# A two-layer trunk: mLSTM input by pairs of tiles with folded gate weights, and expert groups whose wide member runs ahead

## The edit

- The block weights of q, k and v are multiplied into the gate weights early in the kernel (`spread_gates`, `fold_gates`), during the first modulation products. The gates then are two products a tile, of x_c and x_m, where there were three, of q, k and v; v is made in one layout only.
- x_m, convolution and q, k, v run in pairs of tiles, q, k, v three pairs behind x_m.
- The gate arithmetic after the last pair is interleaved with the first head's scores and the four z tiles of its chunk; the two diagonals of `diag_m` have a buffer each.
- In each expert group the rounds of the wide member stand at places given by `WIDE_AFTER`, earlier than those of the narrow ones. Its last outputs are turned and scattered, and in the first group the second group's tokens gathered, as `Extra` pieces between narrow units, one PSUM bank each. The wide member has two buffers of hidden values (`ehw`) where it had one.
- The end runs by halves (128 tokens): the last sum, its square on ScalarE, its product with the gate, and the last addition.

```diff
...
+AHEAD = 3
+
+
...
+WIDE_AFTER = [[1, 4, 6, 9, 11, 14, 16], [1, 3, 5, 6, 8, 10, 11]]
+BASE = HALF * 3
+
+Unit = namedtuple("Unit", "member round wide fill fills silu turn down downs")
+Extra = namedtuple("Extra", "kind at half fill")
 
 
 def plan_groups():
 
-    fill = turn = down = 0
-    plans = []
-    for places in GROUPS:
-        units = []
-        for r in range(EJ):
-            for i in [1, 0] + list(range(2, len(places))):
+    fill = silu = turn = down = 0
+    plans, extras = [], []
+    for g, places in enumerate(GROUPS):
+        narrow = [(i, r) for r in range(EJ) for i in range(1, len(places))]
+        order = []
+        for count, unit in enumerate(narrow):
+            order += [(0, r) for r, after in enumerate(WIDE_AFTER[g]) if after == count] + [unit]
+        wide_end = order.index((0, EJ - 1)) + 2
+        later = {wide_end + 1: [("turn", st, half) for st in range(TT) for half in range(2)]}
+        for t in range(TT):
+            later[wide_end + 2 + t] = [("spread", t, half) for half in range(2)]
+        if g == 0:
+            later[len(order)] = [("gather", k, 0) for k in range(KT // 2)]
+            later[len(order) + 1] = [("gather", k, 0) for k in range(KT // 2, KT)] + [("near", i, 0) for i in range(KT // 2)]
+        units, more = [], {}
+        for s in range(len(order) + 2):
+            if s < len(order):
+                i, r = order[s]
                 wide = i == 0
-                units.append(Unit(i, r, wide, fill, STEP if wide else 1, turn, down, STEP if wide else 1))
+                units.append(Unit(i, r, wide, fill, STEP if wide else 1, silu, turn, down, STEP if wide else 1))
                 fill += units[-1].fills
+                silu += units[-1].fills
                 down += units[-1].downs
                 turn += 0 if wide else 1
+            more[s] = []
+            for kind, at, half in later.get(s, []):
+                more[s].append(Extra(kind, at, half, fill))
+                fill += 1
         plans.append(units)
-    return plans
-
-
-UNITS = plan_groups()
+        extras.append(more)
+    return plans, extras
+
+
+UNITS, EXTRAS = plan_groups()
...
+        fold = area(4 * 3 * IT * 2 * MH, after_acc + 3 * P).rearrange("p (o k n) -> p o k n", o=4, n=2 * MH)
+        spreads = area(4 * P).rearrange("p (o g i) -> p o g i", o=4, i=4)
...
-            for j in range(4):
-                act.wait_ge(conv_ready, j + 1)
-                for t in range(4 * j, 4 * j + 4):
+            for p in range(IT // 2):
+                act.wait_ge(conv_ready, p + 1)
+                for t in range(2 * p, 2 * p + 2):
                     ins = act.activation(xc[:, t], xc[:, t], ACT.Silu, bias=conv_b(t))
                 ins.then_inc(xc_ready, 1)
...
+            def spread_gates(pair):
+
+                if pair:
+                    pe.wait_ge(fold_taken, 2)
+                else:
+                    pe.wait_ge(spreads_ready, 1)
+                    pe.wait_ge(tables_ready, 1)
+                for i in range(2):
+                    o = 2 * pair + i
+                    pe.matmul(ps[:, 4 + i, 0:3 * IT * 2 * MH], spreads[:, o].rearrange("p g i -> p (g i)"),
+                              w_gates.rearrange("p k n -> p (k n)"), start=True, stop=True).then_inc(spread_full, 1)
+
...
             for j in range(2, EARLY):
+                spread_gates(j - 2)
                 mod_product(0, j, j)
...
-            def mlstm_in(j):
+            def mlstm_in(j, g):
                 i = chunk("mlstm_in", j * WC)
                 w = slot_up(i % SLOTS)
-                for g in range(2):
-                    b = bank()
-                    for c in range(2):
-                        ins = up_tile(b[:, c * S:(c + 1) * S], w, 2 * g + c)
-                    ins.then_inc(u_full, 1)
-
-            for j in range(4):
-                mlstm_in(j)
-
-
-            def gate_products(t):
-                pe.wait_ge(u_free, FILLS["qkv"] + 2 * (t + 1))
-                if t == 0:
+                b = bank()
+                for c in range(2):
+                    ins = up_tile(b[:, c * S:(c + 1) * S], w, 2 * g + c)
+                ins.then_inc(u_full, 1)
+
+            def qkv_pair(p):
+
+                pe.wait_ge(xc_ready, p + 1)
+                if p == 0:
                     pe.wait_ge(small_loaded, 16 * 2)
                     pe.wait_ge(t_free, 5)
-
-                for m, src in enumerate((xm[:, t, PAD:PAD + S], k_in[:, t], vT2[:, t % 2])):
-                    ins = pe.matmul(ps[32 * m:32 * m + 2 * MH, 4 + m, 0:S], w_gates[:, m * IT + t, :], src,
-                                    start=(t == 0), stop=(t == IT - 1))
-                ins.then_inc(gates_full, 1)
-
-            for t in range(IT):
-                pe.wait_ge(xc_ready, t // 4 + 1)
-                pe.wait_ge(bd_ready, t + 1)
-                blocks = bd[:, t % 2]
-                xt = xm[:, t, PAD:PAD + S]
-                b = bank()
-                pe.matmul(b[:, 0:S], blocks[:, 2], xt, start=True, stop=True)
-                pe.matmul(b[:, S:S + P], xt[:, 0:P], blocks[:, 2], start=True, stop=True)
-                pe.matmul(b[:, S + P:2 * S], xt[:, P:S], blocks[:, 2], start=True, stop=True).then_inc(u_full, 1)
-                b = bank()
-                pe.matmul(b[:, 0:S], blocks[:, 0], xc[:, t], start=True, stop=True)
-                pe.matmul(b[:, S:2 * S], blocks[:, 1], xc[:, t], start=True, stop=True).then_inc(u_full, 1)
-                if t:
-                    gate_products(t - 1)
-            gate_products(IT - 1)
-
...
+                values, queries, pair_keys = [bank() for _ in range(3)]
+                for i in range(2):
+                    t = 2 * p + i
+                    pe.wait_ge(bd_ready, t + 1)
+                    blocks = bd[:, t % BDS]
+                    xt = xm[:, t, PAD:PAD + S]
+                    for q in range(TT):
+                        v_ins = pe.matmul(values[:, i * S + q * P:i * S + (q + 1) * P], xt[:, q * P:(q + 1) * P], blocks[:, 2],
+                                          start=True, stop=True)
+                    q_ins = pe.matmul(queries[:, i * S:(i + 1) * S], blocks[:, 0], xc[:, t], start=True, stop=True)
+                    k_ins = pe.matmul(pair_keys[:, i * S:(i + 1) * S], blocks[:, 1], xc[:, t], start=True, stop=True)
+                    if i:
+                        v_ins.then_inc(u_full, 1)
+                        q_ins.then_inc(u_full, 1)
+                        k_ins.then_inc(u_full, 1)
+                    for m, src in enumerate((xc[:, t], xt)):
+                        ins = pe.matmul(ps[32 * m:32 * m + 2 * MH, 4 + m, 0:S], w_gates[:, 2 * m * IT + t, :], src,
+                                        start=(t == 0), stop=(t == IT - 1))
+                    ins.then_inc(bd_read, 1)
+
+            for p in range(IT // 2 + AHEAD):
+                if p < IT // 2:
+                    mlstm_in(p // 2, p % 2)
+                if p >= AHEAD:
+                    qkv_pair(p - AHEAD)
 
...
+            m_scores(0)
+            scored = u.n
+            w = slot_up(chunk("mlstm_in", 4 * WC) % SLOTS)
+            z_banks = []
+
+            def z_tile(c):
+
+                if c % 2 == 0:
+                    z_banks.append(bank())
+                ins = up_tile(z_banks[-1][:, c % 2 * S:(c % 2 + 1) * S], w, c)
+                if c % 2:
+                    ins.then_inc(u_full, 1)
+
+            pe.wait_ge(gates_T_ready, 1)
+            for t in range(TT):
+                ins = pe.matmul(ps[:, 7, t * 2 * MH:(t + 1) * 2 * MH], gates_T[:, t * P:(t + 1) * P], eight[:], start=True, stop=True)
+            ins.then_inc(gates_full, 1)
+            z_tile(0)
+            pe.wait_ge(logf_ready, 1)
+            pe.matmul(ps[:, 6, 0:MH], tri[:], logf[:, 0], start=True, stop=True)
+            pe.matmul(ps[:, 6, MH:2 * MH], ones[:], logf[:, 0], start=True, stop=False)
+            pe.matmul(ps[:, 6, MH:2 * MH], tri[:], logf[:, 1], start=False, stop=True).then_inc(cum_full, 1)
+            z_tile(1)
+            for t in range(TT):
+                pe.wait_ge(diag_ready, 3 + t)
+                pe.matmul(ps[:, 4 + t], ones[:], diag_m[:, t], start=True, stop=True).then_inc(cum_full, 1)
+            for c in range(2, WC // P):
+                z_tile(c)
+            m_values(0, scored)
+            for h in range(1, MH):
                 m_scores(h)
                 scored = u.n
-                mlstm_in(4 + h)
-                if h:
-                    m_turn(h - 1)
+                for g in range(2):
+                    mlstm_in(4 + h, g)
+                m_turn(h - 1)
                 m_values(h, scored)
             m_turn(MH - 1)
             broadcast_gate(5)
...
-                def turn_wide_output():
-                    pe.wait_ge(mulled, units[-1].fill + units[-1].fills)
-                    pe.wait_ge(group_x, KT * 2)
-                    last = [v for v in units if v.wide][-1]
-                    pe.wait_ge(added, last.down + last.downs)
```

(198 more changed lines are left out.)

123 lines of the change are left out of this document (47 added, 76 removed).

## The program it belongs to

```python
def mlstm_layer(h, w_in, conv_w, conv_b, w_q, w_k, w_v, w_gate, b_gate, skip, norm_g, w_out):
    x_m, z = jnp.split(h @ w_in, 2, axis=-1)          # 2048 wide each
    xp = jnp.pad(x_m, ((0, 0), (MLSTM_CONV - 1, 0), (0, 0)))
    conv = sum(xp[:, j:j + S] * conv_w[j] for j in range(MLSTM_CONV)) + conv_b
    x_c = jax.nn.silu(conv)
    def headwise(t, w):
        return jnp.einsum('bsgi,gio->bsgo', t.reshape(B, S, -1, QKV_BLOCK), w).reshape(B, S, MLSTM_INNER)
    q = headwise(x_c, w_q)
    k = headwise(x_c, w_k)
    v = headwise(x_m, w_v)
    gates = (jnp.concatenate([q, k, v], axis=-1) @ w_gate + b_gate).astype(jnp.float32)
    i_pre, f_pre = gates[..., :NH], gates[..., NH:]
    hh = mlstm_cell(q, k, v, i_pre, f_pre)            # reshaped to 4 heads of 512
    hh = head_layernorm(hh, norm_g.reshape(NH, DH)).reshape(B, S, MLSTM_INNER)
    out = (hh + skip * x_c) * jax.nn.silu(z)
    return out @ w_out

def moe_swiglu(h, w_router, b_router, w_gate, w_up, w_down):
    t = h.reshape(B * S, D)
    ...                                               # softmax, top 2 of 8, weights scaled to sum 1
    for e in range(N_EXPERTS):                        # 3 matrices of 1024 x 3584 each
        y = y + combine[:, e:e + 1] * swiglu(t, w_gate[e], w_up[e], w_down[e])

    # around each: x = x + mod * rmsnorm(y, g), with h = modulate(rmsnorm(x, g), shift, scale)
```

## Baseline

| | |
|---|---|
| median of three | 1737.97 us (1736.64 to 1738.95) |
| profiled execution | 1734.87 us, its span 1733.1 us |
| TensorE matmul busy | 1513.4 us, 87% |
| VectorE busy | 469.1 us, 27% |
| ScalarE busy | 152.9 us, 9% |
| transfers | 483.58 MB, mean 279 GB/s |
| granted TensorE clock, mean | 0.935 |
| chain that ended last | PE 68%, DMA 14%, DVE 7%, issue 5% |

### Profiler output for the unedited kernel

One profiled execution on the slowest core, in us unless ns is written; L12 is line 12 of the kernel. 1 busy time (PEld: TensorE's weight loads), 2 busy tenths in 40 slices (PEclk: granted clock), 3 DMA queues, 4 the chain that ended last, 5 costly groups with the idle time before them and its releaser, 6 DMA issues.

```text
span 1733.1 us, 21515 instructions
## 1 busy us (share of the span) xinstructions
PE 1513.4 (87%) x9424; PEld 1098.9 (63%) x9424; DVE 469.1 (27%) x1027; ACT 152.9 (9%) x380; POOL 36.7 (2%) x83
## 2 busy tenths in 40 slices
PE   4996879999988898788869998988988899888986
PEld 3854367884476577334327867756756488677874
DVE  1567227350146534213111111111111311111113
ACT  1005110000101111011000000000000000000000
POOL 1000000000000100000000000000000000000000
PEclk8996989999989899898989999999999999899998
DMA  9993119868422010274997999999999879999992
GB/s 338 386 392 136 49 50 367 312 216 306 163 107 106 1 49 0 79 260 148 398 392 288 395 393 393 395 394 393 394 395 397 324 295 392 394 394 393 393 396 86
DMA packets 205816, 483.58 MB, mean 279 GB/s; under 512 B 4226, under 2 KB 6683, under 8 KB 205699
## 3 DMA queue, kind: packets, MB, share of 16 engines
q1 hardware_dynamic: 205090, 481.46, 74.4%
q10 hardware_dynamic: 608, 0.47, 0.1%
HBM read 480.86 MB, written 1.05 MB: 278 GB/s over the span
## 4 chain that ended last, share of the span: by engine, by line
PE 68%; DMA 14%; DVE 7%; issue 5%; SPq 4%; ACT 1%; POOL 1%; DVEq 0%; ACTq 0%; POOLq 0%
PE ps L1070 19%; PE ps L1502 11%; DMA ring<-in_moe_w_gate 10%; PE ps L1057 8%; PE ps L1560 6%; PE ps L1518 5%; PE ps L1349 3%; SPq L540 3%; DMA ring<-in_moe_w_down 2%; PE ps L1102 2%; PE ps L1570 1%; PE ps L1463 1%; PE ps L1525 1%; DMA ring<-in_mod_w 1%; SPq L537 1%
## 5 line engine op out<-in xcount | busy, mean ns | idle before, releaser
L1070 PE MATMUL ps<-hT,ring 128*128 128x256 f32 x1472 | 328.8, 385 | 11.1 <-DVE hT L1822 9.3
L1070 PEld LDWEIGHTS ps<-hT,ring 128*128 128x128 f32 x1472 | 282.5, 193 | 53.9 <-DVE hT L1822 10.2
L1502 PE MATMUL ps<-arena,ring 128*128 128x208 f32 (+1 forms) x1792 | 294.1, 326 | 2.3 <-DMA ring<-in_moe_w_gate 2.3
L1502 PEld LDWEIGHTS ps<-arena,ring 128*128 128x128 f32 x1792 | 291.1, 190 | 5.0 <-DMA ring<-in_moe_w_gate 4.6
L1518 PE MATMUL ps<-ring,arena 128*32 128x256 f32 x1792 | 122.5, 432 | 62.4 <-issue 62.4
L1057 PE MATMUL ps<-ring,arena 128*128 128x512 f32 x368 | 161.3, 600 | 1.9 <-DVE arena L1952 1.9
L1560 PE MATMUL ps<-arena,ring 128*128 128x208 f32 (+1 forms) x896 | 149.3, 327 | 1.7 <-DMA ring<-in_moe_w_down 1.7
L1560 PEld LDWEIGHTS ps<-arena,ring 128*128 128x128 f32 x896 | 145.2, 190 | 2.8 <-DMA ring<-in_moe_w_down 2.0
L1518 PEld LDWEIGHTS ps<-ring,arena 128*32 128x32 f32 x1792 | 66.9, 124 | 117.8 <-issue 90.0
L1057 PEld LDWEIGHTS ps<-ring,arena 128*128 128x128 f32 x368 | 70.9, 193 | 91.9 <-issue 89.8
L1788 DVE SCALAR_TENSOR_TENSOR arena<-ring,cond,arena 128x512 f32<-128x512 f32 x140 | 105.2, 752 | 5.0
(11 more groups left out here) (314 smaller groups left out, 1069.3 us busy)
## 6 DMA issues: line engine op xcount, KB each, us to landing
ring<-in_moe_w_gate SPq DMA_DIRECT2D x56, 2048.0 KB, 19.5
ring<-in_moe_w_up SPq DMA_DIRECT2D x56, 2048.0 KB, 22.1
ring<-in_moe_w_down SPq DMA_DIRECT2D x56, 2048.0 KB, 19.6
ring<-in_mod_w SPq DMA_DIRECT2D x24, 2048.0 KB, 16.3
ring<-in_mlstm_w_in SPq DMA_DIRECT2D x8, 2048.0 KB, 8.3
ring<-in_attn_w_in SPq DMA_DIRECT2D x6, 2048.0 KB, 19.7
ring<-in_ffn_w_gate SPq DMA_DIRECT2D x5, 2048.0 KB, 13.1
ring<-in_ffn_w_up SPq DMA_DIRECT2D x5, 2048.0 KB, 12.4
```

The source lines that it names most:

```text
L1070: ins = pe.matmul(dst, w[:, k, c * P:(c + 1) * P], hT[:, k, :], start=(k == 0), stop=(k == KT - 1))
L1502: ins = pe.matmul(dst, weights_in[:, k, ft * P:(ft + 1) * P], xq[:, k, base:base + w], start=(k == 0), stop=(k == KT - 1))
```

## On the chip

Change in run time: -2.4%.

The changed kernel takes 1696.73 us (median of four, 1694.19 to 1698.24) against 1737.54 us, a ratio of 0.9763 (95% interval 0.9746 to 0.978). That is 41 us less; 52 were forecast (1686 us, range 1666 to 1710), so the time lies inside the range, 10.7 us above its middle. The profiled execution has a span of 1692.5 us, against 1733.1 before.

A forecast was written before the change was run, and what follows sets the result against it. TensorE and what it waits for bound the mLSTM stage, transfers at about 394 GB/s the expert stage. From 1738 us, 19 (mLSTM), 15 (change of groups) and 18 (tail) come off: 1686 us, range 1666 to 1710.

The forecast's parts named there:

- The mLSTM stage: mLSTM stage: removed products and filled waits, less the fold's cost, save about 19 us, all of which reaches the end.
- the change of groups: Expert stage, slices 31 and 32: 18.6 us of lost transfer shrinks to 3 when work is spread among narrow units; 15 saved.
- the tail: Kernel end: 34 us follow the last byte; moving work out and ending by halves leaves about 16, 18 saved.
- 32 removed products: mLSTM stage: dropping the third gate product and turned value product, at 0.22 us per product, saves 7 us.
- 13 us of waits: mLSTM stage: pairwise convolution and z products in the gate arithmetic remove 13 of 17 us of TensorE waits.
- the fold: Early fold of the gates: four added products and a few VectorE operations where transfers bound cost 0 to 2 us.
- The third gate product: mLSTM stage: its removal counts among the 32 products of 256 columns, priced at 0.22 us each on TensorE.
- waits of 9.5 and 5.1 us: mLSTM stage: TensorE waits of which most can go through pairwise convolution and z products filling the gate arithmetic.
- the 17 us named: mLSTM stage: TensorE waits of 9.5, 5.1 and 2.3 us, of which 13 us were counted as removable.
- The other side: Expert groups: early wide rounds delay TensorE, transfers lose 20 us per group, VectorE stalls mLSTM; 1745 us; slower: chance 0.04.

## Looking back

### Why the forecast was right in direction and range and 11 us too optimistic

**The main cause.** The kernel is 41 us (2.4%) faster because of two halves. The mLSTM stage is 19.7 us shorter, and since the transfers there stand idle with a full ring and bound the rest, the saved time reaches the end: with this half alone the kernel took 0.9871 of the time before, about 22 us less (16 by the spans of the two traces). The expert stage gives the rest, 21 us by the traces: 10.4 us less transfer time lost at the change of groups (7.8 for 18.2 us) and a tail after the last weights that is 13.5 us shorter (23.1 for 36.6 us), less 2.4 us lost elsewhere in the stage. Some 3 of the 10.4 us came with the mLSTM half alone, which lost 15.0 us there. The 11 us by which the forecast was too low are 4.6 at the change of groups, 4.5 in the tail and 2.4 elsewhere.

**The mLSTM stage: the sum was right, its terms were not.** The forecast was 7 us for 32 removed products, 13 us of waits, 1 us back for the fold, 19 together; measured are 19.7. That the sum came out is luck: its errors made up for one another.

- *The products.* The forecast divided busy time by the count in the trace and took 0.22 us for a product. But one float32 product stands as two records: sixteen tiles with one product each show a count of 32. In the chain, at the full granted clock, a tile behind another took 2.48 us before and takes 2.05 now, 0.43 less, so the sixteen turned value products were worth 7 us, not 3.5. The third gate product, priced the same, saved nothing: a tile's gate products took 0.54 us when they were three and when they are two, and with the third one put back 96 records take 9.8 us in an otherwise unchanged stage, where 64 take 9.7. The two errors cancelled. (The 11.5 us of busy time that the trace gives the turned product are no price for it: the groups of that stretch add up to 142 us, of which TensorE was busy 127.8, since records overlap, and its first one, right behind a wait, took 1.15 us.)
- *The waits.* The forecast named waits of 9.5 and 5.1 us as ones that mostly go. They stayed, 9.6 and 5.1 us: it read them from one window (560 to 830 us) in which the gate arithmetic and the four heads stand side by side, and they belong to the heads, which the change leaves alone. Of the 17 us named, only the 2.3 ahead of the diagonals went. The idle time of TensorE between the stage's start and the second head fell by 6.5 us, from 16.1 (143.95 minus 127.83 busy) to 9.6 (124.28 minus 114.64): 2.3, 2.6 and 1.5 us in the gate arithmetic, and 2.5 of the 6.3 us for the last convolution, which lay ahead of that window; 2.4 us of new waits came back.
- *The clock, which the forecast put at nothing.* The larger part of the stage's gain, 13.2 us, is busy time: 7 us are the turned product, and 6 the same products at a mean granted clock of 0.97 instead of 0.92. Before, the clock was low behind the waits: from 551 to 562 us, behind a wait of 6.0 us, it was 0.77, and in the gate arithmetic (588 to 604 us) 0.68, and products there took up to twice as long (the two diagonals 2.09 and 2.08 us, after 1.72 both together). After, TensorE is busy 10.7 of 12 us in the gate arithmetic (582 to 594 us), and the clock stays at 1.00.
- *What filled the waits.* Moving the two z products out of the gate arithmetic cost 6.0 us of the stage: 4.5 us of waits came back, and the diagonals took 3.78 us for 1.72. Making all of x_m first cost 9.3 us of it, of which 4.3 are idle time, nearly all of it more waits for GpSimd's block weights, and the rest goes with a lower clock. These two overlap with the idle and busy time above; they are not further terms of the 19.7.
- *The fold.* It was put at 0 to 2 us. The eight kernels that have it start the stage between 480.4 and 483.2 us, the one trace without it at 480.6, so its cost can't be told from nothing.

**The change of groups: the mechanism was right, the size off by 4.6 us.** The forecast read 18.6 us of lost transfers and let 3 remain; 7.8 remain, about 4 us in each of two pauses. The first comes when the second group starts (220 and 123 GB/s in two parts of 3.5 us). What the forecast left out there is a standstill of TensorE where the program for the second group is picked, with no cause that the profile shows: 12.2 us, and 11.9 to 12.3 in every kernel with the new expert stage, where it was 6.8 with the old one. With the 6 us of scatter ahead of it the ring isn't read for 18 us. Why it grew is open. The second pause comes while the group's first wide unit, 19.09 us of TensorE on two chunks, holds the ring (109 and 218 GB/s). It was there before as well and has nothing to do with the pieces. The gain hangs on both parts of the change: with all pieces placed behind the last unit 16.7 us were lost, with the wide rounds late and the pieces crowded into the last two places 14.6 us, and with the expert stage left as it was 15.0.

**The tail: the mechanism was right, the size off by 4.5 us.** The forecast had a tail of 34 us and let 16 remain, 18 saved; it was 36.6 us and is 23.1, 13.5 saved. Two things were missed. The last chunk lands well after the point to which its bytes add up at full rate, 1669.4 us: in the kernel whose wide rounds of the second group end two units earlier TensorE waited for it until 1674.1 us, while the rate died away (254 GB/s from 1667 to 1669 us, 147 to 1671, then 66, 33 and 16 in a us each). And from the last down product to the end it is still 17 us (1675.34 to 1692.5), by the chain 5.8 us of the down product and the scatter, 5.1 of sums, squares and gate products, 1.8 for the normalisation and the last additions, and 4.4 for the store. The scatter pieces that still stand in the last 26 us were my first explanation, and by the trace it fell: moved away, they changed the start of the last down product by 1.2 us.

**Elsewhere.** Some 2.4 us go back in two slices of the expert stage that move 274 and 383 GB/s where 288 and about 394 were the rates before. No run isolates this.

**The other side.** The forecast gave 1745 us if early wide rounds made TensorE late and the transfers paused. They hardly did: between 1420 and 1640 us both kernels move 394 GB/s, and TensorE is busy 202.5 of 220 us after, 198.7 before. With 3.59 and 1.73 us of TensorE for a narrow unit in the chain and 16 us of transfer there was room for the wide ones' 29 us.

### What to carry to other kernels

In a kernel bound by its weight transfers a pile of TensorE work that reads no weights costs whatever the ring can't bridge: cut it into pieces between units that are light for TensorE, and run the heavy units ahead so that light ones are left to take the pieces. Where the ring is full and the transfers stand, look for independent products to put into every wait of TensorE's; six microseconds hung on the place of two, part of them waits and part the clock that stayed up. Before pricing a product, check how many records one instruction leaves, and whether its neighbours run beside it; then read a repeated piece in the chain, not the busy time of a group. And look at what the engines do where a new program is entered: no forecast from the products alone would hold those 12 us.

### What the runs showed of the hardware that I had not expected

- Gate products of 8 columns of weights, written to PSUM partitions 0, 32 and 64 of three banks, cost the same for two as for three: 0.54 us a tile in either case, each single record lasting 0.38 us. The Trainium skill, "TensorE: Matmul & The Clock Gate", section "Part 3: Packing small matmuls — row/col tiling", says that with fewer than 128 columns of weights several products can run at the same time in the array, each on 32 columns of it that its output's PSUM partitions pick. The trace agrees, with 9.7 us for 64 records and 9.8 for 96.
- With all x_m made first TensorE was busy for 3.8 of 6.5 us while it waited for the last convolution, and in the next 11 us the mean granted clock was 0.84: some groups of four records took 0.96 and 1.16 us that take 0.54 and 0.64 us a tile later. In the changed kernel TensorE was busy for 3.9 of 6.6 us at the same wait, and the clock stayed at 1.00 behind it. So a wait can be paid for twice, and what decides between the two the runs don't show.
- A chunk of 2 MB in a saturated ring took 19 to 21 us from issue to landing, and the last one landed 4.7 us after the point to which the bytes sum up at full rate, since the last bytes came at a falling rate. A kernel that waits for it can start only that much later than the rates say.
- Where a group's program is entered TensorE stood still with nothing that the profile shows to wait for: 9.0 us ahead of the first group and 12.2 us ahead of the second in the changed kernel, 10.2 and 6.8 before. What it waits for is open.
